# Expert gate and up weights landed two rows to a partition, and a last layer norm on VectorE alone

**Profile.** How to read it: one execution, slowest core, us unless ns; L and a number is a source line. 1 busy time by engine, 2 the same in 40 slices (tenths; PEclk the granted TensorE clock), 3 DMA queues, 4 the chain that set the end, 5 groups by cost and what they waited for, 6 DMA issues and landing times.

```text
span 720.1 us, 16094 instructions
## 1 busy us (share of the span) xinstructions
PE 611.8 (85%) x6076; PEld 449.4 (62%) x6076; DVE 396.9 (55%) x646; ACT 300.0 (42%) x560; POOL 77.5 (11%) x66
## 2 busy tenths in 40 slices
PE   3999999779799899999994399999999998879800
PEld 3988886678688788856783256655565654545500
DVE  3988213778845942450485634663726464644358
ACT  5964225397612534450112042643426345334232
POOL 1003500300000510000000610000000000000054
PEclk9999999989979999999997599999999999898955
DMA  9954733211332074174329539899999999999063
GB/s 292 361 119 163 247 117 93 31 60 59 121 97 76 1 245 164 59 245 164 118 87 374 211 102 348 298 399 397 399 398 376 398 397 398 398 396 372 22 229 128
DMA packets 89063, 161.25 MB, mean 224 GB/s; under 512 B 16705, under 2 KB 36289, under 8 KB 89025
## 3 DMA queue, kind: packets, MB, share of 16 engines
q1 hardware_dynamic: 82752, 139.78, 54.4%
q0 software_dynamic: 3776, 13.64, 5.5%
q10 hardware_dynamic: 2496, 7.34, 2.8%
HBM read 147.10 MB, written 13.63 MB: 223 GB/s over the span
## 4 chain that ended last, share of the span: by engine, by line
PE 52%; DVE 13%; SPq 9%; DMA 9%; issue 7%; ACT 7%; DVEq 1%; ACTq 1%; POOL 0%; POOLq 0%
PE psum L1984 10%; PE psum L1669 9%; PE psum L1671 9%; PE psum L1670 9%; SPq L562 9%; PE psum L2007 5%; DMA land<-in_w_up_e 4%; PE psum L1883 2%; PE psum L1867 2%; DVE wring L1100 2%; DMA x_rows<-xres 2%; PE psum L1993 2%; DVE xres L1135 1%; PE psum L1679 1%; DMA scr<-in_wk_mem 1%
## 5 line engine op out<-in xcount | busy, mean ns | idle before, releaser
L1984 PE MATMUL psum<-scr,kvm 128*32 128x256 f32 x2560 | 152.7, 390 | 10.8 <-DVE kvm L1601 9.8
L1984 PEld LDWEIGHTS psum<-scr,kvm 128*32 128x32 f32 x2560 | 81.4, 112 | 65.1 <-issue 17.3
L1100 DVE TENSOR_TENSOR wring<-stage,wring 128x1024 fp32r<-128x1024 f32 x42 | 52.3, 1275 | 94.8 <-ACT wring L695 94.6
L1582 DVE COPY scr<-land 128x2048 f32 x60 | 72.0, 1219 | 30.6 <-DMA land<-in_w_up_e 14.7
L2007 PE MATMUL psum<-scr,qs 128*32 128x256 f32 x1280 | 77.1, 381 | 3.6 <-issue 1.5
L1669 PE MATMUL psum<-actT,wring 128*128 128x512 f32 (+1 forms) x192 | 71.9, 375 | 3.5 <-DVE actT L1151 3.5
L1670 PE MATMUL psum<-actT,wring 128*128 128x512 f32 (+1 forms) x192 | 71.3, 371 | 0.0
L1671 PE MATMUL psum<-actT,wring 128*128 128x512 f32 (+1 forms) x192 | 71.3, 371 | 0.0
L1004 ACT ACTIVATE scr<-land 128x2048 f32 x30 | 57.2, 1907 | 19.8 <-PE psum L1984 10.8
L695 ACT ACTIVATE wring<-stage 128x1024 fp32r<-128x1024 f32 x42 | 42.9, 1061 | 52.6 <-PE psum L1671 36.7
L2007 PEld LDWEIGHTS psum<-scr,qs 128*32 128x32 f32 x1280 | 41.3, 110 | 31.7 <-issue 7.2
(11 more groups left out here) (262 smaller groups left out, 957.6 us busy)
## 6 DMA issues: line engine op xcount, KB each, us to landing
land<-in_w_gate_e SPq DMA_DIRECT2D x60, 512.0 KB, 11.5
land<-in_w_up_e SPq DMA_DIRECT2D x60, 512.0 KB, 11.8
land<-in_w_down_e SPq DMA_DIRECT2D x30, 1024.0 KB, 13.0
stage<-in_w_in SPq DMA_DIRECT2D x10, 512.0 KB, 5.2
moe_rows<-kvm ACTq DMA_DIRECT2D x40, 128.0 KB, 4.9
scr<-in_wk_mem SPq DMA_DIRECT2D x4, 1024.0 KB, 11.9
moe_rows<-qs POOLq DMA_DIRECT2D x8, 512.0 KB, 6.2
stage<-in_wv_mem SPq DMA_DIRECT2D x8, 512.0 KB, 4.5
```

What stands on the lines that cost most here:

```text
L1100: eng.tensor_tensor(wring[:, w % RING, 1, s], landed(w, h), wring[:, w % RING, 0, s].bitcast(F32), ALU.subtract).then_inc(w_lo, 1)
L1582: eng.tensor_copy(scr[:, i, :], land[:, bass.ds(((e + 1) & 1) * 6 + i, 1), :] .rearrange("p a n -> p (a n)")).then_inc(w_copied[i], 1)
L1984: i = eng.matmul(psum[j * GW:(j + 1) * GW, 2 + g % 2, 0:CB], xgT[:, k, gx * GW:(gx + 1) * GW], scr[:, k // 2, s:s + CB], start=k == 0, sto ...
```

**Old kernel.**

| what | value |
|---|---|
| median time, 3 runs | 725.38 us (723.65 to 730.56) |
| the profiled execution's own time, its span | 722.2 us, 720.1 us |
| busy PE, DVE, ACT, POOL | 611.8, 396.9, 300.0, 77.5 us |
| first load by a computed expert number, last weight copy waiting for a landing | 427.5 us, 661.5 us |
| end of TensorE's work, about | 683.8 us |
| tail: first VectorE accumulation, end of the last norm | 692.3 us, 716.8 us |
| one set of eight transposes of gathered rows (L1970) in the chain of waits | 1.02 us |
| DMA, whole span | 161.25 MB, mean 224 GB/s, 89,063 packets |

**Computes.**

```python
# xt: 512 x 1024; 16 experts, each with w_gate, w_up (1024 x 512) and w_down (512 x 1024); two experts per token
y = jnp.zeros_like(xt)
for e in range(N_EXPERTS):
    h = jax.nn.silu(xt @ w_gate[e]) * (xt @ w_up[e])
    y = y + gates[:, e:e + 1] * (h @ w_down[e])
x = _layer_norm(DEEPNORM_ALPHA * x + y, ln3_g[l], ln3_b[l])   # the output
```

**Patch.** Pieces 0 to 3 of an expert land otherwise. Before, partition p got rows p and p + 128 of the 256, each row of gate and of up as its own run of 2,048 bytes. Now partition p gets rows 2p and 2p + 1, which are neighbours in memory, as one run of 4,096 bytes of gate and one of up. Down pieces stay as they were, runs of 4,096 bytes. For the rows to meet their tokens' features, the transposes of gathered rows read every second column, and the matmuls of gate and up find their 256 columns at other places. In the tail the last layer norm runs on VectorE alone for all four tiles; the steps of ScalarE and GpSimd are gone.

```diff
@@ load_moe, SyncE
-                n, at = (F, i * 256) if i < 4 else (D, (i - 4) * 256)
                 for u, key in enumerate(("w_gate_e", "w_up_e") if i < 4 else ("w_down_e",)):
...
-                    eng.dma_start(dst.rearrange("p (k u n) -> p k u n", k=2, n=n)[:, :, u, :],
-                                  w[at:at + 256, :].rearrange("(k p) n -> p k n", p=P)).then_inc(moe_in[i], 16)
+                    if i < 4:
+
+                        eng.dma_start(dst[:, u * 2 * F:(u + 1) * 2 * F],
+                                      w[i * 256:(i + 1) * 256, :].rearrange("(p k) n -> p (k n)", p=P)
+                                      ).then_inc(moe_in[i], 16)
+                    else:
+                        eng.dma_start(dst.rearrange("p (k n) -> p k n", n=D),
+                                      w[(i - 4) * 256:(i - 3) * 256, :].rearrange("(k p) n -> p k n", p=P)
+                                      ).then_inc(moe_in[i], 16)
@@ stores of the output, SyncE
-                if t < NT - 1:
-                    eng.wait_ge(y_ready, t + 1)
-                else:
-                    eng.wait_ge(ln_done, 3 * NT + 1)
+                eng.wait_ge(ln_done, 3 * NT + t + 1)
@@ GpSimd, end
-            for t in range(NT - 1):
-                eng.wait_ge(normed, t + 1)
-                eng.tensor_tensor(xres[:, t, :], xres[:, t, :], lngb[:, 1, :], ALU.add).then_inc(y_ready, 1)
@@ ScalarE, end
-            def last_scale(t):
-                eng.wait_ge(centred, t + 1)
-                eng.activation(xres[:, t, :], xres[:, t, :], ACT.Copy, scale=rstd[:, t:t + 1]).then_inc(normed, 1)
...
             for t in range(NT):
                 norm_deviation(3, t)
-                if t >= 1:
-                    last_scale(t - 1)
@@ norm_rest, VectorE
-                if n <= 1 or t == NT - 1:
-                    eng.wait_ge(lngb_in, 32 * (n + 1))
-                    link(eng.scalar_tensor_tensor(x, x, nmean[:, t:t + 1], lngb[:, 0, :], ALU.add, ALU.mult))
-                    eng.scalar_tensor_tensor(x, x, rstd[:, t:t + 1], lngb[:, 1, :], ALU.mult, ALU.add
-                                             ).then_inc(ln_done, 1)
-                else:
-
-                    eng.wait_ge(lngb_in, 32 * (n + 1))
-                    eng.scalar_tensor_tensor(x, x, nmean[:, t:t + 1], lngb[:, 0, :], ALU.add, ALU.mult
-                                             ).then_inc(centred, 1)
+                eng.wait_ge(lngb_in, 32 * (n + 1))
+                link(eng.scalar_tensor_tensor(x, x, nmean[:, t:t + 1], lngb[:, 0, :], ALU.add, ALU.mult))
+                eng.scalar_tensor_tensor(x, x, rstd[:, t:t + 1], lngb[:, 1, :], ALU.mult, ALU.add).then_inc(ln_done, 1)
@@ x_T, TensorE
-                    i = eng.transpose(psum[:, k // 4, (k % 4) * P:(k % 4 + 1) * P], xg[:, k * P:(k + 1) * P], ident)
+                    i = eng.transpose(psum[:, k // 4, (k % 4) * P:(k % 4 + 1) * P],
+                                      xg[:, k // 2 * 256 + k % 2:(k // 2 + 1) * 256:2], ident)
@@ gate_up, TensorE
-                        s = (k % 2) * D + j * CB
+                        s = j * CB // F * 2 * F + k % 2 * F + j * CB % F
```

More of the change, by code:

```diff
@@ L411, in encoder_layer @@
         back_in = [sem(f"back_in{i}") for i in range(NT * TOPK)]
-        centred = sem("centred")
-        normed = sem("normed")
-        y_ready = sem("y_ready")
         y_stored = sem("y_stored")
```

**Forecast.** The prediction took the weight stream to bound the expert stage's end, after the dip near 545 us, and VectorE the tail. It summed 725.4 - 4 (stream) - 1.7 (tail) = 719.7 us, range 715.5 to 724.0.

**Outcome.** Change in run time: -0.83%.

| | kernel before | changed kernel |
|---|---|---|
| median time, 20 runs each | 725.57 us (723.17 to 730.56) | 719.98 us (716.83 to 723.01) |
| ratio of the times | | 0.9917, 95% interval 0.9898 to 0.9937 |
| the profiled execution: its time, its span | 722.2 us, 720.1 us | 720.83 us, 718.3 us |
| DMA packets | 89,063 | 72,678 |

The kernel is 5.6 us faster by the medians and 6.0 us by the ratio. The two profiled executions lie only 1.4 us apart: that of before was quicker than any of the 20 timed runs, that of after slower than its own median. So the traces show where the time went, and the timed runs say how much.

The account below looks back on a forecast made before the run.

Parts of the forecast that it names:

- 4 us from a faster weight stream: Expert stage: gate and up in 4,096-byte runs go from 390 to 409 GB/s, 0.5 us per expert; 4 us taken.
- 1.7 us from the tail: Tail: without GpSimd's additions VectorE's chain ends the last norm about 1.6 to 2 us sooner; 1.7 us taken.
- Which experts count: Expert stage: only some 7.3 experts after the dip near 545 us gain; before it TensorE paces, faster stream mostly lengthens the dip.
- my own 3.6: Expert stage: 0.5 us for each of some 7.3 experts from the dip to the last landing, 3.6 us.
- the last groups follow the stream: End of expert stage: TensorE, starved by the stream until 647 us, should have its last groups move with it.
- its lower sum: Tail: the 1.7 us entered, from about 1.6 to 2, beside 6.1 us of stretching off and 3.8 us of passes on.
- The rival, transposes that cost double: TensorE's chain: ten sets take 1.02 us more each, about 730 us; slower by over 1% was given 0.05.

**Why the prediction was right, and where its terms were off.**

I had forecast 719.7 us from 725.4: 4 us from a faster weight stream in the second half of the expert stage (the experts whose weights TensorE has to wait for) and 1.7 us from the tail behind it, the accumulation of the gathered rows and the last layer norm. It came out at 719.98 us, and each part was then measured alone.

**The main cause is the length of the runs in which gate and up weights land.** A run is the contiguous stretch of memory that goes to one partition. With the new landing alone the kernel was 4.1 us faster by the ratio (0.9943, 0.9925 to 0.9962). With the changed kernel's order of rows and its tail, but runs of 2,048 bytes, nothing of that was left: 0.9968, beside 0.9963 for the new tail alone. With runs of 1,024 bytes it took 739.7 us. The stream ran at about 352 GB/s with 1,024, 390 with 2,048 and 411 with 4,096 bytes. Per run on one of 16 engines that is 46.5, 84.0 and 159.5 ns (length times 16 over rate). The last two differ by 75.5 ns for 2,048 bytes, which leaves 8.5 ns fixed for each run; by that a run of 1,024 bytes would take 46.3 ns, and it took 46.5. That figure was worked out before the kernel with 1,024 bytes ran. The rate with 2,048 bytes varies from 386 to 394 GB/s, and with its two ends the fixed part comes out at 7 to 10 ns. Why a run has such a fixed cost no run here shows; the time SyncE takes to issue a load is not it, as the same shortest issue, 0.54 us, went with 390 GB/s at 2,048 bytes and with 352 at 1,024.

The Trainium skill (DMA: Bandwidth & Descriptors, § Why small descriptors are slow) names a cost of this kind, some 3 cycles of fixed overhead per packet besides its 32-byte beats. These runs agree in kind, and their 7 to 10 ns are two to three times what 3 cycles of the 850 MHz on that page make (an estimate, 3.5 ns); the measurement decides. The fabric ceiling of 435 GB/s that the Trainium skill gives on the same page (§ Specifications) is about what the 75.5 ns for 2,048 bytes come to as well (2,048 times 16 over 75.5 ns, 434 GB/s).

**Which experts count: held.** Near 545 us the rate of the weight stream dips for some microseconds. I had said that up to there TensorE sets the pace, so that a faster stream there only lengthens the dip. The down matmuls of the first 30 of 40 groups, up to 604.5 us of the kernel before, came at the same distances in both traces within 0.15 us: 5.90 or 5.93 us in both for a plain group, and 7.17 for 7.04 us where a set of transposes comes between. All of the stage's gain came behind them: to the next group it was 13.8 us before, with TensorE waiting for weights, and 9.2 us after. The DMA engines, meanwhile, reached a pause of 3 us at 77 GB/s or less near 545 us, where the lowest 0.75 us slice of before had 202. So of the 13 experts loaded from 427 us on, which all stream faster, only the last seven or so paid: 3.6 us computed, 3.1 us earlier landing in the traces, 4.1 us (2.8 to 5.4) by the timed runs. My 4 us were a little above my own 3.6; these runs do not decide between the two.

**That the last groups follow the stream: held in one execution, by half in another.** With the landing alone, last landing and TensorE's end both came 2.5 us sooner than before, counted from the start of the stage. In the changed kernel's profiled execution the landing came 2.8 us sooner and the end only 1.45. The PE timeline behind that landing shows why; first the changed kernel, then the landing alone:

```profile
662.84 3.29 PE L1968 MATMUL psum<-scr,kvm 128*32 128x256 f32 x32 [2.65 <-DVE kvm L1583]
```

```profile
661.55 1.93 PE L1992 MATMUL psum<-scr,kvm 128*32 128x256 f32 x32 [2.70 <-DVE kvm L1607]
```

The same 32 matmuls, after idling 2.65 and 2.70 us, took 3.29 us in one and 1.93 in the other: in the first the granted clock had fallen to half, 1.2 GHz, in the second it stayed at full speed, 2.4 GHz. The windows of the two, with the clock third from the end:

```profile
662.90:665.40 2.50, 2.50 (x25) 1.32 (x29) 0.05 (x1) 0.22 (x1) 0.00 (x0) 0.50 0.50 166
```

```profile
661.60:663.40 1.80, 1.80 (x36) 1.32 (x40) 0.06 (x1) 0.22 (x1) 0.00 (x0) 1.00 0.61 184
```

It cost 1.4 us, and is part of why two profiles differed by less than two medians. It looks like chance between executions: the two kernels do the same up to there, and in the kernel with the new tail alone TensorE idled 3.46 us at this place and kept the full clock. How often it happens no run shows.

**The tail: right mechanism, the size near its lower sum.** I had taken 6.1 us of VectorE steps stretched beside GpSimd's additions off and put three passes of 1.28 us on, which makes 2.3 us, and then entered only 1.7 without a reason. In the traces the stretch from first accumulation to last norm went from 24.5 to 22.6 us, 1.9 us less. The kernel with the new tail alone was 2.7 us faster by the timed runs (1.0 to 4.3), an interval that holds both sums. The stretching was VectorE waiting for GpSimd's whole operation: before, an addition on GpSimd ran from 713.40 to 715.74 us, and the VectorE step that started at 713.43 ended at 716.82, 1.08 us behind it, having taken 3.39 us; alone it takes 1.28.

```profile
713.40 2.34 POOL L683 TENSOR_TENSOR xres<-xres,lngb 128x1024 f32<-128x1024 f32 x1 [2.34 <-ACT xres L1075]
713.43 3.39 DVE L1135 SCALAR_TENSOR_TENSOR xres<-xres,rstd,lngb 128x1024 f32<-128x1024 f32 x1
```

The Trainium skill (SBUF — State Buffer, § SBUF: two separate sides) says that the two engines share a port pair as an exclusive lock: a VectorE instruction with two inputs in SBUF and a GpSimd instruction that reads SBUF don't overlap, and the later one waits for all of the other's. The trace agrees to 0.2 us: behind GpSimd's end the VectorE step took 1.08 us of its 1.28.

**The rival, transposes that cost double: fell.** I had feared that transposes which read every second column take twice as long, 1.02 us more a set, and my sum had nothing for them. A set of eight took 1.22 us where it took 1.09. Weight load and matmul of one transpose (shortest, median and longest, ns), of before and of the changed kernel:

```profile
L1970 PEld LDWEIGHTS psum<-cst,kvm x80: 138/141/231, 407.5 to 652.1; 128*128 128x128 f32 x80
L1970 PE MATMUL psum<-cst,kvm x80: 272/273/476, 407.5 to 652.3; 128*128 128x128 f32 x80
```

```profile
L1953 PEld LDWEIGHTS psum<-cst,kvm x80: 194/209/226, 409.3 to 649.6; 128*128 128x128 f32 x80
L1953 PE MATMUL psum<-cst,kvm x80: 281/284/459, 409.4 to 649.7; 128*128 128x128 f32 x80
```

Ten sets make 1.3 us, all told. Up to the 30th group the delays add up, to 0.87 us in the changed kernel; behind it TensorE waits for weights and has that time. With these transposes, the new tail and runs of 2,048 bytes the kernel took 723.22 us, with the new tail alone 723.29.

**What the profiles alone would have misled about.** In the changed kernel's profiled execution the expert stage began 1.9 us later than in that of before. It isn't the change: the kernel with the new tail alone, whose stages up to there are those of before, began 1.5 us later, and offsets of 2.1 and 1.8 us stand at 246 to 249 us already, where the matmuls of one weight piece begin (246.5 us before, 248.6 changed, 248.3 with the tail alone), ahead of the first load that the change touches, at 261 us. The kernel with the new landing alone had them at 246.9.

**What to carry to other kernels.**

Where a DMA stream bounds a stage, look at its rate in windows shorter than one period of what it loads. Two rates that follow two run lengths give the gain in advance, and letting a partition take neighbouring rows, with the reorder taken up by an operand that is read with a stride anyway, gets it for almost nothing. Count the gain only where the stream really bounds: ahead of the last pause of the DMA engines, where the consumer releases the buffers, a faster stream only makes the pause longer. Short elementwise work handed from VectorE to GpSimd in a chain can cost VectorE nearly the whole of GpSimd's time: each addition here stretched a VectorE step by 1.8 to 2.2 us, where the pass itself takes VectorE 1.28.

**What the runs showed that I had not expected.**

- The fixed cost of a run, some 8.5 ns on one engine, fits the three lengths from 1,024 to 4,096 bytes within the resolution of the rates, and halving the runs of before costs far more than doubling them brings: 16.4 us against 4.1. At 352 GB/s the pause near 545 us is gone and the last one lies near 458 us, so some 13 experts pay where seven gained.
- A pause of TensorE of nearly the same length, 2.65 and 2.70 us, left the granted clock at half speed in one execution and at full speed in another, and a pause of 3.46 us left it at full speed in a third.
- The changed kernel's transposes cost TensorE 0.13 us a set, and these runs resolve none of it at the end, as it falls ahead of TensorE's waits for weights.
